# A hybrid mixer layer on eight cores: LayerNorm sums in the transposes' banks, recurrence outputs between the statistics, three transposes moved

**Trace summary.** One profiled execution on the slowest core, in us unless ns is written; L12 is line 12 of the kernel. 1 busy time (PEld: TensorE's weight loads), 2 busy tenths in 40 slices (PEclk: granted clock), 3 DMA queues, 4 the chain that ended last, 5 costly groups with the idle time before them and its releaser, 6 DMA issues.

```text
span 1001.4 us, 16495 instructions; the slowest of 8 cores (995.6 to 1001.4 us)
## 1 busy us (share of the span) xinstructions
PE 908.1 (91%) x5466; PEld 466.4 (47%) x5547; DVE 451.1 (45%) x665; ACT 378.6 (38%) x630; POOL 183.9 (18%) x302
## 2 busy tenths in 40 slices
PE   4967898889889886999899999999999999999994
PEld 2434444444445442444366464554654444444442
DVE  3085446746662767369931222212212444444444
ACT  2466655566556453332242121111112333333333
POOL 6302401330140024112302000000000221122111
PEclk9988999899999997999999999999999999999998
DMA  9994109312630789594118976060341222232211
GB/s 182 158 216 109 43 12 254 100 53 62 177 85 1 191 164 249 170 170 133 54 44 120 168 112 84 1 84 1 42 90 46 90 69 67 89 90 63 72 58 53
DMA packets 71898, 100.88 MB, mean 101 GB/s; under 512 B 4155, under 2 KB 55035, under 8 KB 71801
## 3 DMA queue, kind: packets, MB, share of 16 engines
q1 hardware_dynamic: 42377, 70.43, 24.1%
q0 software_dynamic: 29440, 29.40, 21.3%
HBM read 101.87 MB, written 28.18 MB: 130 GB/s over the span
## 4 chain that ended last, share of the span: by engine, by line
PE 70%; DVE 10%; DMA 7%; issue 6%; ACT 4%; POOL 1%; SPq 1%; DVEq 0%; ACTq 0%; POOLq 0%
PE pg L796 27%; PE pg L1007 16%; PE pg L658 9%; PE pg L1032 6%; PE pg L656 4%; DMA slot<-wu 2%; DVE L L1478 2%; PE pg L771 2%; PE pg L1040 1%; DMA uds<-u 1%; DMA xn2T<-x2s 1%; ACT junk L1059 1%; DMA hst<-xp 1%; DVE ctmp L1694 1%; ACT xtok L1059 1%
## 5 line engine op out<-in xcount | busy, mean ns | idle before, releaser
L796 PE MATMUL pg<-xn2T,slot 128*128 128x512 bf16 (+1 forms) x1577 | 291.0, 344 | 11.6 <-DMA xn2T<-x2s 9.4
L796 PEld LDWEIGHTS pg<-xn2T,slot 128*128 128x128 bf16 x1600 | 156.4, 98 | 142.1 <-issue 19.3
L1007 PE MATMUL pg<-wdn,hid 128*128 128x512 bf16 (+1 forms) x731 | 165.3, 379 | 0.9
L1680 DVE TENSOR_TENSOR hid<-hid,pg 128x512 bf16<-128x512 bf16 (+1 forms) x110 | 65.3, 594 | 212.1 <-PE pg L796 209.4
L1059 ACT ACTIVATE hid<-pg 128x512 bf16<-128x512 f32 (+1 forms) x110 | 57.4, 522 | 254.3 <-PE pg L796 250.3
L1007 PEld LDWEIGHTS pg<-wdn,hid 128*128 128x128 bf16 (+1 forms) x748 | 73.0, 99 | 84.4 <-issue 0.4
L1032 PE MATMUL pg<-wpgs,xn3T 128*128 128x512 bf16 (+1 forms) x265 | 63.7, 379 | 3.4 <-DVE xn3T L1811 3.0
L465 POOL TENSOR_SCALAR ss<-ss 128x1 f32<-128x1 f32 (+1 forms) x68 | 14.7, 216 | 278.0 <-ACT junk L1059 223.7
L658 PE MATMUL pg<-xnT_even,win 128*128 128x512 bf16 x250 | 59.2, 395 | 2.6 <-DVE xnT_even L1432 1.5
L1804 DVE TENSOR_TENSOR hd<-hd,pg 128x512 f32<-128x512 f32 (+1 forms) x34 | 23.4, 687 | 83.0 <-PE pg L1007 78.3
L658 PE MATMUL pg<-xnT_odd,win 128*128 128x512 bf16 x248 | 57.8, 392 | 3.1 <-DVE xnT_odd L1432 2.2
(11 more groups left out here) (221 smaller groups left out, 1145.9 us busy)
## 6 DMA issues: line engine op xcount, KB each, us to landing
u<-uds SPq DMA_DIRECT2D x64, 135.0 KB, 5.0
hst<-xp SPq DMA_DIRECT2D x16, 512.0 KB, 6.5
h1s<-hst SPq DMA_DIRECT2D x16, 512.0 KB, 5.4
hd<-h1s SPq DMA_DIRECT2D x16, 512.0 KB, 4.3
yp<-yb SPq DMA_DIRECT2D x16, 512.0 KB, 2.9
xst<-xp SPq DMA_DIRECT2D x13, 512.0 KB, 5.6
win<-w_in POOLq DMA_DIRECT2D x5, 1024.0 KB, 24.9
slot<-wg POOLq DMA_DIRECT2D x5, 1024.0 KB, 13.0
```

What stands on the lines that cost most here:

```text
L796: ins = e.matmul(bk[:, :cn], lhsT=w[:, k, 128 * n:128 * n + 128], rhs=xn2T[:, k, c0:c0 + cn], start=(k == 0), stop=(k == 7))
L1007: ins = e.matmul(bk[:r, :], lhsT=hid[:, k, tok(i)], rhs=wd[:, k, 512 * half:512 * half + 512], start=(k == 0), stop=(k == 21))
L1680: e.tensor_tensor(out=h_, in0=h_, in1=B.at(("ff", k_, 1))[:, :cn], op=ALU.mult).then_inc(*N("hid", k_))
```

**Old kernel.**

| what | value |
|---|---|
| time, median of 3 runs (lowest to highest) | 1004.96 us (1003.54 to 1005.77) |
| the profiled execution: time / span of its slowest core | 1002.95 us / 1001.4 us |
| spans of all cores | 995.6 to 1001.4 us |
| granted TensorE clock, mean by core | 0.970 to 0.975 |
| busy: PE / PEld / DVE / ACT / POOL | 908.1 / 466.4 / 451.1 / 378.6 / 183.9 us |
| chain of work that ended last, by engine | PE 70%, DVE 10%, DMA 7%, issue 6%, ACT 4% |

**Reference program.**

```python
xn = rmsnorm(h)                      # h: 2048 x 1024 per core
q, fg, iv, og, ca, cg = split(xn @ w_in)          # six blocks of 512 columns
# A: gated linear recurrence, 4 heads, state 128 x 128
o, s_new = hgrn2_scan(silu(q), 1 - forget, iv, log(forget), s0)
o_a = rmsnorm(o) * silu(og)
# B: convolution
u = ca * sigmoid(cg)
z = depthwise_conv31(u) + bias
mu  = mean(z, axis=-1);  var = mean((z - mu)**2, axis=-1)     # over 512 channels
o_b = silu((z - mu) * rsqrt(var + EPS) * gain + bias)
h = h + concat(o_a, o_b) @ w_out
h = h + (silu(rmsnorm(h) @ w_gate) * (rmsnorm(h) @ w_up)) @ w_down
h = h + sigmoid(rmsnorm(h) @ w_ple_gate) * (p @ w_ple_proj)
y = rmsnorm(h)
```

**Patch.** The column sums `ln1` and `ln2` go to the two transpose banks for groups 1 to 3 (read there as 32-bit floats); group 0 keeps them in the six. `out_tile(g, c)` stands ahead of `ln_stat(g, c)`, one after the other, and ScalarE and VectorE get their lists in an order to match. In TensorE's list the first `cat_turn`s come one chunk of og later, two `xT` transposes come between two halves of cg, `conv(g+1, 0)` comes ahead of the `x2T` transposes, and the second of these between two halves of v. VectorE takes `conv_in` and `residual` earlier. The arithmetic is the same.

```diff
+    def ln_sum(g, n):
+
+        if g == 0:
+            return B.at(("ln%d" % n, g))[:]
+        return P.at(("ln%d" % n, g))[:].bitcast(F32)
...
# TensorE, ln_stat
-            if c == 0:
+            if c == 0 and g == 0:
                 bank(("ln1", g), "mr", g)
                 bank(("ln2", g), "var", g)
+            elif c == 0:
+                tbank(("ln1", g), "mr", g)
+                tbank(("ln2", g), "var", g)
...
# TensorE, the list
             conv(g, 2)
             conv(g, 3)
             for c in range(4):
+                B.drop(("U", g, c))
+            for c in range(4):
+                if g == 0 and c >= 2:
+                    transposes(4 + c, "xT", "xnT")
+                out_tile(g, c)
                 ln_stat(g, c)
-                if c == 0:
-                    for k in range(4):
-                        B.drop(("U", g, k))
-            for c in range(4):
-                out_tile(g, c)
-            B.drop(("ln1", g))
-            B.drop(("ln2", g))
             if g == 0:
-                transposes(6, "xT", "xnT")
-                transposes(7, "xT", "xnT")
+                B.drop(("ln1", g))
+                B.drop(("ln2", g))
...
+            in_chunk(g + 1, "og", 0)
             cat_turn(g, 0)
             cat_turn(g, 1)
-            in_chunk(g + 1, "og", 0)
             in_chunk(g + 1, "og", 1)
...
-            else:
+            in_chunk(g + 1, "cg", 0)
+            in_chunk(g + 1, "cg", 1)
+            if g < 2:
                 transposes(4 * g + 10, "xT", "xnT")
                 transposes(4 * g + 11, "xT", "xnT")
-            in_block(g + 1, "cg")
+            in_chunk(g + 1, "cg", 2)
+            in_chunk(g + 1, "cg", 3)
...
             for s in range(4):
                 out_proj(4 * g + s)
+            conv(g + 1, 0)
             transposes(4 * g, "x2T", "x2st")
+            in_chunk(g + 1, "v", 0)
+            in_chunk(g + 1, "v", 1)
             transposes(4 * g + 1, "x2T", "x2st")
-            conv(g + 1, 0)
-            in_block(g + 1, "v")
+            in_chunk(g + 1, "v", 2)
+            in_chunk(g + 1, "v", 3)
...
# ScalarE
             Sb(g, 0)
+            Sb(g, 1)
             if g == 0:
                 x_square(6)
                 x_square(7)
-            z_square(g, 0)
-            Sb(g, 1)
-            z_square(g, 1)
+            conv_out(g, 2)
             Sb(g, 2)
-            conv_out(g, 2)
+            conv_out(g, 3)
             Sb(g, 3)
-            conv_out(g, 3)
-            z_square(g, 2)
-            z_square(g, 3)
             if g == 0:
                 x_norm(6)
+            z_square(g, 0)
+            z_square(g, 1)
+            if g == 0:
+                x_norm(7)
+            o_square(g, 0)
+            z_square(g, 2)
+            o_square(g, 1)
+            z_square(g, 3)
+            o_square(g, 2)
+            o_square(g, 3)
...
-            a(lnA[:], B.at(("ln1", g))[:], AF.Square, 1.0 / 512).then_inc(*N("msq", g))
+            a(lnA[:], ln_sum(g, 1), AF.Square, 1.0 / 512).then_inc(*N("msq", g))
...
# VectorE
+            conv_in(g, 1)
             log_sums(g, 2)
-            conv_in(g, 1)
             conv_in(g, 2)
+            conv_in(g, 3)
             qk_head(g, 1)
             log_sums(g, 3)
-            conv_in(g, 3)
...
                 residual(i0 + 2)
+                residual(i0 + 3)
                 x2_turned(i0)
-                residual(i0 + 3)
-                x2_turned(i0 + 1)
...
                 e.tensor_copy(out=V[:, s, :], in_=B.at(("v", g, s))[:]).then_inc(*N("v", g, s))
+                if g and s == 1:
+                    x2_turned(i0 + 1)
...
-            variance(g)
             head_sums(g, 0)
-            mean_rs(g)
             head_sums(g, 1)
...
             head_sums(g, 3)
+            variance(g)
             head_out(g, 2)
+            mean_rs(g)
             head_out(g, 3)
```

More of the change, by code:

```diff
@@ L737, in ln_stat @@
         def ln_stat(g, c):
-            if c == 0:
+            if c == 0 and g == 0:
                 bank(("ln1", g), "mr", g)
                 bank(("ln2", g), "var", g)
+            elif c == 0:
+                tbank(("ln1", g), "mr", g)
+                tbank(("ln2", g), "var", g)
             e.wait_ge(*W("zb", g, c))
-            e.matmul(B.at(("ln1", g))[:], lhsT=ones_b[:], rhs=lnzb[:, c % 2, :], start=(c == 0), stop=(c == 3))
+            e.matmul(ln_sum(g, 1), lhsT=ones_b[:], rhs=lnzb[:, c % 2, :], start=(c == 0), stop=(c == 3))
             e.wait_ge(*W("sqz", g, c))
-            e.matmul(B.at(("ln2", g))[:], lhsT=ones_b[:], rhs=lnsq[:, c % 2, :], start=(c == 0), stop=(c == 3)).then_inc(*N("ln_use", g, c))
+            e.matmul(ln_sum(g, 2), lhsT=ones_b[:], rhs=lnsq[:, c % 2, :], start=(c == 0), stop=(c == 3)).then_inc(*N("ln_use", g, c))
         def cat_turn(g, c):
@@ L953, in pe @@
                 in_sample("og")
-            else:
+            in_chunk(g + 1, "cg", 0)
+            in_chunk(g + 1, "cg", 1)
+            if g < 2:
                 transposes(4 * g + 10, "xT", "xnT")
                 transposes(4 * g + 11, "xT", "xnT")
-            in_block(g + 1, "cg")
+            in_chunk(g + 1, "cg", 2)
+            in_chunk(g + 1, "cg", 3)
+            if g == 2:
+                in_sample("cg")
             if g == 1:
@@ L962, in pe @@
                 out_proj(4 * g + s)
+            conv(g + 1, 0)
             transposes(4 * g, "x2T", "x2st")
+            in_chunk(g + 1, "v", 0)
+            in_chunk(g + 1, "v", 1)
             transposes(4 * g + 1, "x2T", "x2st")
-            conv(g + 1, 0)
-            in_block(g + 1, "v")
+            in_chunk(g + 1, "v", 2)
+            in_chunk(g + 1, "v", 3)
+            if g == 2:
+                in_sample("v")
         half(0, 0)
@@ L1230, in act @@
                 x_square(7)
-            z_square(g, 0)
-            Sb(g, 1)
-            z_square(g, 1)
+            conv_out(g, 2)
             Sb(g, 2)
-            conv_out(g, 2)
+            conv_out(g, 3)
             Sb(g, 3)
-            conv_out(g, 3)
-            z_square(g, 2)
-            z_square(g, 3)
             if g == 0:
                 x_norm(6)
-            elif g == 3:
+            z_square(g, 0)
[8 more added lines that the diff above has]
+            o_square(g, 3)
+            if g == 3:
                 e.wait_ge(*W("bS", 2))
@@ L1251, in act @@
                 e.wait_ge(*W("z_ln", g - 1, 1))
-            a(lnA[:], B.at(("ln1", g))[:], AF.Square, 1.0 / 512).then_inc(*N("msq", g))
-            if g == 0:
-                x_norm(7)
+            a(lnA[:], ln_sum(g, 1), AF.Square, 1.0 / 512).then_inc(*N("msq", g))
             e.wait_ge(*W("var", g))
             a(lnA[:], lnB[:], AF.Ln, 1.0, epsT[:]).then_inc(*N("rt_ln", g))
-            o_square(g, 0)
             e.wait_ge(*W("rt_ln", g))
             a(lnA[:], lnA[:], AF.Exp, -0.5).then_inc(*N("rs_ln", g))
-            for c in (1, 2, 3):
-                o_square(g, c)
             e.preload_act_table_set(SILU_SET)
@@ L1538, in variance @@
                 e.wait_ge(*W("z_ln_p", g - 1, 3))
-            e.scalar_tensor_tensor(out=lnB[:], in0=B.at(("ln2", g))[:], scalar=1.0 / 512, in1=lnA[:], op0=ALU.mult, op1=ALU.subtract).then_inc(*N("var", g))
+            e.scalar_tensor_tensor(out=lnB[:], in0=ln_sum(g, 2), scalar=1.0 / 512, in1=lnA[:], op0=ALU.mult, op1=ALU.subtract).then_inc(*N("var", g))
         def mean_rs(g):
             e.wait_ge(*W("rs_ln", g))
-            e.scalar_tensor_tensor(out=lnB[:], in0=B.at(("ln1", g))[:], scalar=1.0 / 512, in1=lnA[:], op0=ALU.mult, op1=ALU.mult).then_inc(*N("mr", g))
+            e.scalar_tensor_tensor(out=lnB[:], in0=ln_sum(g, 1), scalar=1.0 / 512, in1=lnA[:], op0=ALU.mult, op1=ALU.mult).then_inc(*N("mr", g))
         def layer_norm(g):
```

**After the run.** Faster: a run takes 1.4% less time than it did.

The changed kernel took 990.34 us (median of four; fastest 989.12) against 1004.25 us for the kernel before: ratio 0.9858, 95% interval 0.9834 to 0.9882, which is 14.2 us of 1004.25. Times in this document are medians of all runs of a kernel, while the ratios leave out its slow runs, those in which the cores of a die ran at a lower clock (here one of the four, at 1135.95 us; without it the median is 990.03). What is said in us of a ratio is the ratio times the kernel before. The forecast was 991, between 981 and 1002.

What follows compares the result with a forecast made beforehand. The prediction took TensorE to bound the mixer and summed its removable waits: 9 us statistics, 3 us cat transposes, 8 us transposes waiting for ScalarE, 20 us. Keeping two thirds, 14 us, gave 1004.96 - 14 = 991 us, between 981 and 1002.

Steps and rivals of the forecast that it cites:

- TensorE bounds the mixer, its gaps are the thing to count: In the mixer, TensorE's list is the chain; no matmul is added or removed, so the gain is a sum of its waits.
- The cat and token transposes: Transposes of cat wait 3.8 us for VectorE, one og chunk hides about 3; those before cg get matmuls put in front.
- its term for the transposes that wait for ScalarE: Transposes before cg and the second x2T, among 12.3 us of waits for ScalarE, get matmuls in front: 8 us counted.
- The statistics, 9 us for groups 0 to 2: At the column sums, the first output tile fills TensorE's gap: 3 us a group, including the 0.83 us lnB wait.
- the way to slower: Variance queues behind VectorE's head sums, ScalarE waits, q chunks lack banks: 4 us over three groups, about 1009 us; slower 0.12.
- Group 3's share: The last group's gain at the column sums, counted as lost because the feed-forward there waits for data from memory.
- The second x2T, the rest of that term: Behind the projection, the second x2T transpose waits for ScalarE; matmuls put in front, within 8 us counted with those before cg.
- An earlier first convolution frees ScalarE, so that the gain is not lost at the next keys: ScalarE stood 4.32 us for the late first convolution, two tiles' norms queued; earlier, it releases them, adding no gain itself.
- Keep two thirds of 20 us: Over the whole sum, gaps partly reopen at the next dependence, so two thirds are kept, written as 14 us.

**Why the time came out as forecast, though three of its terms did not.**

The main cause of the 14.2 us (ratio 0.9858) is the new place of the transposes of cat and of the next tokens between the q block and the projection. With this part alone on the old kernel the time fell by 1.0% (ratio 0.9900, 0.9884 to 0.9915), about 10 us; with this part alone undone in the changed kernel 10.4 us were lost. All the other moves together, without this part, took 0.38% off the kernel before (ratio 0.9962, 0.9945 to 0.9979), about 3.8 us. That the total met the forecast is luck in its parts: the terms missed in opposite directions.

- *TensorE bounds the mixer, its gaps are the thing to count.* Right for the stretch from the state updates to the projection, where 14.0 of the 14.6 us lie by which the feed-forward began earlier. Wrong for the stretch from the projection to the next updates: counted from the projection's start, TensorE came to the key transposes about 11 us earlier over three groups (4.6 + 3.5 + 2.9) and stood there again, and by the state updates 0.9 us were left.
- *The cat and token transposes.* The forecast counted 3 us for those of cat, and of the 8 us of its term for the transposes that wait for ScalarE about 4.7 belong to those in front of cg (1.93 + 0.43 us in two groups): 7.7 us of waits. The waits were sized about right. On the slowest core of the kernel before 8.5 us stood there (with 1.14 + 0.75 us for those of cat in each group), and with this part alone on the old kernel the eight cores' idle time between f and the projection fell by 7.2 us. What the forecast left out, by making its sum one of waits alone, is that the same matmuls also ran faster: TensorE's busy time in that stretch fell by 1.7 us, and rose by 4.0 us when this part was undone in the changed kernel. This goes with TensorE's granted clock, whose mean in that stretch rose from 0.97 to 0.98 in the first case and fell from 0.99 to 0.95 in the second. In the kernel with these moves undone the granted clock averaged 0.67 behind the gaps, and 15 matmuls took 5.30 us where the next 16 took 3.62; with an og chunk put first, the clock there was 1.00. The Trainium skill, TensorE: Matmul & The Clock Gate, Part 1, says "the default state is throttled, and activity releases the throttle". These rows agree with it in part, since in the kernel before the same pair of waits was followed by a clock of 1.00.
- *The statistics, 9 us for groups 0 to 2.* Mis-sized, most of all in group 0: counted as 3 us won there, measured 4.6 us lost. In groups 1 and 2, where the sums lie in the transposes' banks, they won 5.1 us of the 6 counted. In group 0 the sums still hold two of the six banks until VectorE's late statistics, and the second f chunk stood 3.26 us for one of them. The forecast had named half of this as the way to slower: the variance queues behind the head sums and ScalarE waits for it. ScalarE did, 12.1 us over four groups against 2.9 before, but TensorE stood for a bank in group 0 alone. With the whole move undone the kernel took 990.61 us, 0.25% more by the ratios and within the noise of the two; with group 0 alone back in the old order the ratio was 0.9824 against 0.9858, and these two intervals overlap a little. The forecast's 1009 us for that way does not follow from its own words: 4 us in each of three groups beyond what is gained would be 1017. Group 3's share was lost, as forecast: from its updates to the feed-forward 25.5 us before, 25.8 after.
- *The second x2T, the rest of that term.* It won its own wait and next to nothing of the total: with everything behind the projection put back the ratio was 0.9864, the same within the noise.
- *An earlier first convolution frees ScalarE, so that the gain is not lost at the next keys.* ScalarE's 4.32 us wait did go, and yet the gain was lost at the keys, by another engine. The change had moved VectorE's emptying of the second transpose bank behind two copies of v, and the keys need that bank: 3.7 and 3.6 us in two groups, 7.8 us in all on the slowest core. With that one instruction back ahead of the copies the ratio was 0.9801 (0.9785 to 0.9816), 5.7 us better than the change as made.
- *Keep two thirds of 20 us.* Two thirds are 13.3; the forecast wrote 14, for the measured 14.2. The parts missed: 10 us instead of 7.7, at most about 5 instead of 9, under 1 instead of 3.3. A discount was right for two terms, whose gaps reopened or were made up for by new ones, and wrong for the one whose gaps stayed shut.

What stays open: the exact net of the statistics, what the moves behind the projection are worth apart from one another, and how far the reload of the tile buffer limits the stretch from the projection to the updates. A fourth buffer for the tiles, which would take away the reload's wait, was not tried.

**What to carry to other kernels.**

Before counting a gap as gain, follow the engine to its next wait and ask who will end that one: here 8.5 us of gaps brought about 10 us, because no later wait took them back and TensorE's clock stayed up, while about 11 us elsewhere brought under 1. When a producer is moved forward, check the reader that empties its bank in the other engine's list; one VectorE instruction behind two copies cost 5.7 us. And a move of work between pools of banks has to be judged for each group, since the one left out may lose what the others win.

**What the runs showed of the hardware that was not expected.**

A gap cost more than its length. Two transposes' waits of 1.14 and 0.75 us left TensorE busy for 2.31 of 4.20 us, and the 15 matmuls behind them took 5.30 us at a mean granted clock of 0.67, where 16 at 1.00 took 3.62: about 1.7 us more for 1.9 us of waiting. It did not come after every such gap: in the kernel before, on its slowest core, the matmuls behind the same pair ran at 1.00, and those behind the next pair of waits at 0.58.

Cores with the same work differed by more than most of the effects in question. The feed-forward's first matmul came between 367.0 and 374.5 us on the eight cores of the changed kernel, between 381.1 and 387.5 before. So the stages here are means over the cores; the slowest core alone would mislead.
